# Cache and input layouts that need no transposes: one change to a two-layer inference kernel

## The chip, the cores and the metric

The kernel runs on one core of a Trainium2 chip, all in fp32. The metric is the time of one execution on the device in microseconds, the median of several runs. Engines: TensorE (PE; its weight loads are shown as PEld), VectorE (DVE), ScalarE (ACT), GpSimd (POOL), SyncE (SP). SP and POOL do little else than issue DMA.

## The reference

Two layers of one inference step of a hybrid decoder, for 288 rows: a prompt of 256 rows and 8 samples of 4 rows (each with 256 rows of past). D = 1024, 8 attention heads of 64 in two key/value heads, 4 mLSTM heads of 128. Layer 0 has a dense feed-forward part, layer 1 a mixture of 8 experts, two per row.

```
h = rmsnorm(x);  z = h @ w_in          # q, 3 k/v pairs, branch gates, u, o, i/f gates, channel gates
# A: sparse attention: compressed blocks + selected blocks + window, mixed by the branch gates
compress(kv): blocks of 32 rows, stride 16;  hid = gelu(einsum('bnlhd,lde->bnhe', blocks + pe, w1));  hid @ w2
s = q . kc + bias;  p = softmax(s)     # and likewise for the selected blocks and the window
# B: mLSTM: causal conv over u, q/k/v, exponential input gate i, sigmoid forget gate f, state C, n, m
x = x + (sigmoid gates merge A @ w_up_a, B @ w_up_b) @ w_out
x = x + ffn(rmsnorm(x))                # dense SwiGLU (layer 0), top-2 of 8 experts (layer 1)
outputs: y, new k/v rows, the window buffers, and the states C, n, m, conv
```

## The kernel before

One program per engine is written out by hand, in the order in which the engine runs it; engines wait for each other through semaphores. Most operands lie in one tile, `arena`, whose regions the kernel lays out itself and uses again and again (names such as `kvT2`, `C0`, `kTs`, `X_at` are offsets in it). SP loads weights into three ring slots, in an order written out and as slots come free; POOL issues the loads of caches and states, and the stores. Helpers: `mm` (L822) and `tr` (L826, a transpose on TensorE) make all matmuls, `copy` (L1521) and `fn` (L1518) most of ScalarE's work, L1924 VectorE's two-operand work. A matmul in fp32 leaves two records in the trace.

TensorE's order in a layer, as far as it bears on the change:

1. In layer 0 x and the small vectors come by rows and are transposed: 2 transposes of the vectors, 24 of x (8 column tiles of 128 by 3 row tiles), each tile evicted by ScalarE.
2. The q projection, the square sums of the norm; 4 transposes of the conv state; the kv projection (`KV_HALF` = 396 columns twice, in three products of rounded and residual parts); u and o projections.
3. Eight matmuls for the mLSTM's i and f gates (`if`, L957 to L961), 288 columns.
4. Compressed rows. The cache rows of the 8 samples and the prompt's own (written to the output `p_cmp` and loaded again, since a block wants 16 rows side by side) lie row by row in `cmpN`; 36 transposes turn them (L963 to L973), and `compressed()` has ScalarE and VectorE copy them by turns into `kvT2`, [2 (k/v), 8 r, 19 s, 16 y]. All 34 loads have one semaphore, `cmp_in`. Then 6 transposes of the prompt's keys.
5. `hid`: 32 matmuls of 285 columns, each of which reads `kvT2` as 19 x 15 columns.
6. `mqk` (mLSTM q and k), `kc` (the second compression matrix), gate tile 0 of 16 channel-gate tiles; compressed scores `cs`, 16 matmuls of 64 rows with a drain between the two key heads (L1032 to L1041); gate tile 1; two transposes `cx_t` of the probabilities.
7. The attention loop: scores, gate tile, `turn` (transposes of probabilities), values, for 8 heads. Toward its end `keys_turned` transposes the samples' past keys, 8 and 8 for the first four samples, later 16 for the others; ScalarE and VectorE evict them into `kTs`. Sample scores, probabilities and values follow between gate tiles.
8. mLSTM: one transpose of the state n (`nld`), then the heads, which read `C0`; up-projections and merge; 6 transposes of n and conv (L1305 to L1311), the output projection.

The lines of steps 4 and 5:

```
for s in range(9):
    ...
    for v in range(2):
        for h in range(KVH):
            o = (v * KVH + h) * P
            m = tr(ps[:, 4 + s % 2, o:o + P], x[:, v * KVH + h, :])
    m.then_inc(ct_pe.sem, 1)
...
        m = mm(ps[:, 6 + v, 0:285], cw1[:, v, j, :], kvT2[:, v, j % 8, :, j // 8:j // 8 + NC_BLK],
               j == 0, j == 15)
```

POOL's order in a layer: conv state, 32 loads of compressed rows (64 KB), m and n, then the stores of new rows, a copy of the window buffers from device memory to device memory (2 MB), the reload of `p_cmp` in two halves, the samples' gates through a scratch buffer, the samples' past keys and values (`swK`, `swV`), `C0`, the second four values, the state stores.

Of the kernel before, what the change touches and what calls it, by code (L numbers as in the profile page):

```python
# [20 lines left out]
P = 128  # L21
# [22 lines left out]
OFF_G = OFF_KV + 768  # L44
OFF_U = OFF_G + 24
OFF_O = OFF_U + 512
OFF_IF = OFF_O + 512
OFF_GA = OFF_IF + 8
OFF_GB = OFF_GA + D
KV_HALF = 396  # L50
# [141 lines left out]
def build(nc, a, outs):  # L192
    with ExitStack() as ctx:
# [50 lines left out]
        kv = take(3 * 792).rearrange("p (m c) -> p m c", m=3)  # L244
# [4 lines left out]
        cmpN = take(9 * 512, X_at).rearrange("p (s c) -> p s c", s=9)  # L249
# [7 lines left out]
        kvT2 = take(2 * 8 * 19 * 16, Y_at).rearrange("p (v r s y) -> p v r s y", v=2, r=8, s=19)  # L257
        swK = [take(2048, at).rearrange("p (r b g c) -> p r b g c", r=2, b=4, g=2) for at in (X_at, Y_at)]
        C0 = take(NB * MH * 129, Y_at).rearrange("p (b h e) -> p b h e", b=NB, h=MH)
        cvp_at = Y_at + 4096  # L260
        cvp = take(512, cvp_at)
        Z_at = pos[0]
        take(KD * N)
        kTs = take(2048, Z_at).rearrange("p (r b x) -> p r b x", r=2, b=4)
# [21 lines left out]
        nout = take(256, B_at + 2380)  # L286
        stmp = take(132, B_at + 2636)
        nsum = take(129, B_at + 2380)
        cvo = take(512, B_at)
# [11 lines left out]
        nld = take(P)  # L301
# [16 lines left out]
        KcT = take(144, ring0 + 1664).rearrange("p (s x) -> p s x", s=9)  # L318

        wif = take(288, ring0 + SLOT + 4096).rearrange("p (k n) -> p k n", k=KD)  # L320
# [3 lines left out]
        vrow = take(2 * P, ring0 + 2 * SLOT + 2720)  # L324
# [3 lines left out]
        xtok = take(3 * D, Z_at).rearrange("p (m c) -> p m c", m=3)  # L328
# [35 lines left out]
        mhigh = [alias(f"dense_high_{i}", 2048, Y_at + 2048 * i) for i in range(2)]  # L364
# [114 lines left out]
        def ev(name, per=1):  # L479
# [5 lines left out]
        s_xin, cb_in = ev("x_in"), ev("bias_constants_in", 16)  # L485
# [3 lines left out]
        w8_pe, vt_pe0, xt_pe, bias_pe, bs_pe = ev("setup_tensor", 15).steps(1, 1, 8, 4, 1)  # L489
        warm_ev, w8_ev, bs_ev = ev("setup_vector", 3).steps(1, 1, 1)  # L490
        vt_ev0, xt_ev, bias_ev = ev("setup_scalar", 13).steps(1, 8, 4)
        sq_ev, ss_pe0, var_ev, sd_ev, h_ev = ev("sq_done", KD), ev("sumsq_pe"), ev("var_done"), ev("std_done"), ev("h_done", KD)
        cvp_in, cmp_in = ev("conv_in", 16), ev("cmp_in", 16 * 34)
        q_pe, cv_pe, kv_pe, u_pe, o_pe, if_pe, ct_pe, kt_pe, hid_pe, mqk_pe, kc_pe = ev("mixer_tensor", 43).steps(
            4, 1, 8, 4, 4, 1, 9, 1, 2, 8, 1)
        xg_ev, q_ev, kv_ev, u_ev, cst_ev, uc_d, if_ev, qz_ev = ev("mixer_vector", 26).steps(8, 4, 6, 4, 1, 1, 1, 1)
        cv_ev, gs_ev, o_ev, uc_a, ct_a, kt_ev, lf_a, lf_a2, row_a, hid_ev, kc_a = ev("mixer_scalar", 19).steps(
            1, 1, 4, 1, 5, 1, 1, 1, 1, 2, 1)
        lf_d, ct_d, lf_d2, row_d, c_ev, mqk_ev, hidr_ev, kc_d = ev("compress_vector", 19).steps(1, 4, 1, 1, 2, 8, 1, 1)
# [6 lines left out]
        sw_in = ev("past_in", 28 * 16)  # L506
        skt_pe, skt_a, skt_d = ev("skt_pe", 8), ev("skt_evA", 4), ev("skt_evD", 4)
# [4 lines left out]
        m0_in, c0_in, n0_in = ev("m0_in", 16), ev("c0_in", 16), ev("n0_in", 16)  # L512
# [23 lines left out]
        cp_pe, om_pe, no_pe = ev("mlstm_out_tensor", 6).steps(1, 4, 1)  # L536
# [7 lines left out]
        st_kv, st_state = ev("st_kv", 16 * 12), ev("st_state", 16 * 8)  # L544
# [86 lines left out]
        def compressed(s, v):  # L631

            x = ps[:, 4 + s % 2, 256 * v:256 * v + 256]
            return kvT2[:, v, :, s:18:9, :], x.rearrange("p (h y r) -> p r h y", h=KVH, r=8)

# [184 lines left out]
        def _(pe):  # L820
# [61 lines left out]
            for l in range(2):  # L882
# [149 lines left out]
                for v in range(KVH):  # L1032
# [7 lines left out]
                    if v == 0:  # L1040
                        pe.drain()  # L1041
# [1851 lines left out]
```

## Time and profile before

| | |
|---|---|
| median of 3 runs | 1577.52 us (1575.74 to 1582.42) |
| span of the profiled execution | 1578.1 us |
| TensorE busy | 1552.6 us, 98% |
| weight loads, VectorE, ScalarE, GpSimd busy | 77%, 43%, 26%, 11% |
| mean granted TensorE clock | 0.992 |

The rows that the prediction rests on stand in a section below. The profiled execution has no time of its own beside its span; the runs are other executions of the same program. In the rows "x" is a count, `out<-in` names the tiles, the release of an idle time stands in brackets, and a clock of 1.00 is 2.4 GHz. Records of TensorE overlap, since matmuls are pipelined: the pace is the distance from one start to the next.

### The profile page before, as it was taken

How to read it: one execution, taken by the hardware profiler on the slowest of the kernel's cores; microseconds unless marked ns; L12 is line 12 of the kernel's file. 1: busy time of each engine (PE TensorE's matmuls, PEld its weight loads, DVE VectorE, ACT ScalarE, POOL GpSimd, SP SyncE). 2: the span in 40 equal slices, each digit the busy share in tenths (PEclk: the TensorE clock that was granted, in tenths of full speed). 3: DMA queues.
4: the chain of work that ended last, by engine and by line, in shares of the span. 5: the costliest groups of instructions: out<-in, count | busy, mean ns of one | idle time of the engine just before them, and what ended most of it. 6: DMA issues, size and time to landing. Idle time of an engine off the chain costs nothing.

```text
span 1578.1 us, 33276 instructions
## 1 busy us (share of the span) xinstructions
PE 1552.6 (98%) x13884; PEld 1218.2 (77%) x13884; DVE 685.9 (43%) x1617; ACT 407.1 (26%) x852; POOL 168.7 (11%) x239
## 2 busy tenths in 40 slices
PE   9999999999999999999999999999999999999998
PEld 6877776799999978777768477777777777777774
DVE  3563524776654266353364442324242331324235
ACT  3342433253433234343323101011111111010102
POOL 4231012200000043301320100000000000000000
PEclk9999999999999999999999999999999999999999
DMA  9749253555545296524349699999999999999993
GB/s 282 201 149 279 81 134 81 175 176 165 161 154 174 88 235 187 157 81 123 93 135 388 249 364 424 411 420 408 423 407 421 410 416 422 410 425 398 424 422 153
DMA packets 149774, 422.38 MB, mean 268 GB/s; under 512 B 15974, under 2 KB 109446, under 8 KB 124996
## 3 DMA queue, kind: packets, MB, share of 16 engines
q1 hardware_dynamic: 136768, 381.62, 64.9%
q0 software_dynamic: 12448, 38.45, 8.0%
q8 instruction: 109, 1.79, 0.5%
q10 hardware_dynamic: 420, 0.28, 0.1%
q14 instruction: 29, 0.24, 0.0%
HBM read 402.25 MB, written 22.19 MB: 269 GB/s over the span
## 4 chain that ended last, share of the span: by engine, by line
PE 95%; DVE 3%; DVEq 1%; issue 1%; ACT 0%
PE ps L822 92%; PE ps L826 3%; DVE arena L1924 2%; DVEq L2162 1%; DVE arena L2163 0%; DVE arena L2671 0%; DVE arena L2078 0%; ACT arena L1521 0%; ACT arena L1518 0%; DVEq L2172 0%; DVE arena L2069 0%; DVE arena L2068 0%; DVEq L2081 0%; DVE arena L2345 0%; DVE arena L2083 0%
## 5 line engine op out<-in xcount | busy, mean ns | idle before, releaser
L822 PE MATMUL ps<-arena 128*128 128x288 f32 (+17 forms) x2560 | 456.9, 357 | 7.5 <-DVE arena L1924 2.3
L822 PEld LDWEIGHTS ps<-arena 128*128 128x128 f32 (+8 forms) x2560 | 319.6, 166 | 128.3 <-issue 53.5
L822 PE MATMUL ps<-weights_in,item_rows 128*32 128x384 f32 (+1 forms) x4608 | 348.3, 450 | 0.0
L822 PEld LDWEIGHTS ps<-weights_in,item_rows 128*32 128x32 f32 x4608 | 282.0, 110 | 60.0 <-issue 8.2
L1924 DVE TENSOR_TENSOR arena<-arena,ps 96x384 f32<-96x384 f32 (+7 forms) x138 | 66.9, 518 | 466.8 <-ACT arena L1518 439.3
L1518 ACT ACTIVATE arena<-ps 32x384 f32<-32x384 f32 (+5 forms) x174 | 78.4, 451 | 646.9 <-PE ps L822 635.0
L822 PE MATMUL ps<-weights_in,gated 128*32 128x512 f32 x2040 | 240.5, 592 | 0.0
L822 PEld LDWEIGHTS ps<-weights_in,gated 128*32 128x32 f32 x2040 | 128.6, 110 | 79.9 <-issue 76.5
L2589 DVE STREAM_TRANSPOSE gated<-arena 32x192 f32<-32x192 f32 (+1 forms) x384 | 135.2, 352 | 7.7
L822 PE MATMUL ps<-weights_in,item_first 128*32 128x384 f32 x1536 | 132.6, 490 | 1.0 <-issue 0.8
L822 PEld LDWEIGHTS ps<-weights_in,item_first 128*32 128x32 f32 x1536 | 93.1, 111 | 37.2 <-issue 14.3
L1518 ACT ACTIVATE arena<-arena 128x128 f32<-128x128 f32 (+12 forms) x191 | 75.4, 409 | 125.9 <-DVE arena L1924 79.3
L1521 ACT ACTIVATE arena<-ps 128x512 f32<-128x512 f32 (+18 forms) x186 | 75.3, 446 | 123.9 <-PE ps L822 95.5
L822 PE MATMUL ps<-rows_high,ffn_high 128*128 128x288 f32 x352 | 104.6, 297 | 0.0
L822 PE MATMUL ps<-rows_low,ffn_high 128*128 128x288 f32 x352 | 103.8, 295 | 0.0
L822 PE MATMUL ps<-rows_high,ffn_low 128*128 128x288 f32 x352 | 103.5, 294 | 0.0
L1924 DVE TENSOR_TENSOR ffn_low<-ffn_in,ffn_high 128x2048 fp32r<-128x2048 f32 (+1 forms) x34 | 74.8, 2226 | 37.1 <-ACT ffn_high L1521 37.0
L1924 DVE TENSOR_TENSOR arena<-ps,arena 128x256 f32<-128x256 f32 (+8 forms) x104 | 42.5, 425 | 78.1 <-PE ps L822 74.4
L1521 ACT ACTIVATE ffn_high<-ffn_in 128x2048 fp32r<-128x2048 f32 (+1 forms) x34 | 62.0, 1854 | 30.8 <-PE ps L822 30.8
L826 PE MATMUL ps<-arena 128*128 128x128 f32 (+6 forms) x393 | 60.8, 282 | 6.8 <-DVE arena L1924 3.0
L822 PEld LDWEIGHTS ps<-rows_high,ffn_low 128*128 128x128 f32 x352 | 66.3, 188 | 0.0
L822 PEld LDWEIGHTS ps<-rows_low,ffn_high 128*128 128x128 f32 x352 | 66.1, 188 | 0.1
(216 smaller groups left out, 1583.0 us busy)
## 6 DMA issues: line engine op xcount, KB each, us to landing
weights_in<-in_moe_w SPq DMA_DIRECT2D x142, 1536.0 KB, 13.2
weights_in<-in_moe_w SPq DMA_DIRECT2D x48, 1024.0 KB, 12.8
ffn_in<-in_ffn_w SPq DMA_DIRECT2D x30, 1024.0 KB, 7.7
arena<-in_w_in SPq DMA_DIRECT2D x32, 384.0 KB, 4.0
arena<-in_w_out SPq DMA_DIRECT2D x16, 384.0 KB, 3.7
token_slots<-arena SPq DMA_DIRECT2D x13, 384.0 KB, 7.2
dense_in<-in_w_in SPq DMA_DIRECT2D x8, 594.0 KB, 6.9
arena<-in_cache_cmp POOLq DMA_DIRECT2D x64, 64.0 KB, 6.7
```

The lines of the kernel that those rows point to most:

```text
L822: return nc.tensor.matmul(out, lhsT, rhs, start=start, stop=stop)
L826: return nc.tensor.transpose(out, x, ident[0:k, 0:k])
L1518: return nc.scalar.activation(out, x, f, **kw)
L1521: return nc.scalar.activation(out, x, ACT.Copy, scale=scale)
L1924: return V.tensor_tensor(out, x, y, op)
L2162: dve.drain()
L2589: i = V.transpose(gT[c % 2][part, 0:CHW[c] // P, rows], gm[rows, 0:CHW[c]].rearrange("p (f x) -> p f x", x=P)[:, :, part])
```

## The change

The host hands the inputs over in the layout in which the stages read them, and takes two outputs in the layout in which they arise. In the kernel:

- x comes with columns on partitions (two loads of 590 KB), the small vectors come turned as well; the 26 transposes of the start and ScalarE's 9 evictions go. The loads of compressed rows in layer 0 wait for x instead of its last transpose.
- Conv state and n state come turned: 4 + 1 transposes a layer go; new n and conv are stored as they lie, so 6 more go, and ScalarE copies n at the end, after VectorE's last state step.
- The i and f gate columns stand among the columns of the kv projection (`KVW` = 804, `KV_HALF` = 402). Three transposes replace the 8 `if` matmuls.
- The compressed cache lies in device memory with the head dimension ahead of the rows, and is loaded in 16 loads of 128 KB straight into `kvT2`/`kvU`; 4 transposes stay, for the prompt's own rows, and two ScalarE copies. `kvT2` is now [38 s, 16 y, 8 r], so the columns of a `hid` matmul lie 8 floats apart. `hid` waits for the cache, the four transposes wait for the reload.
- Compressed scores take both key heads in one matmul, with a block-diagonal operand `KcB` (128 x 32), so 8 matmuls of 32 columns replace 16 of 15, and the drain goes.
- The samples' past keys come turned (`win_keys` and the first half of `cache_slc`); `keys_turned` goes with its 32 transposes and 8 evictions a layer. The keys of the second four are loaded after the o projection, those of the first four with their values after `hid`, `C0` after the second sample scores.

```
-KV_HALF = 396
+KVW = 804
+KV_I, KV_G, KV_F = 768, 772, 800
+KV_HALF = KVW // 2
...
-        kvT2 = take(2 * 8 * 19 * 16, Y_at).rearrange("p (v r s y) -> p v r s y", v=2, r=8, s=19)
+        kvT2 = take(38 * P, X_at).rearrange("p (s y r) -> p s y r", s=38, r=8)
+        kvU = take(36 * P, X_at + P).rearrange("p (u s x) -> p u s x", u=4, s=9)
...
-            sp.dma_start(xtok[:, 0:2, :], a["x_prompt"].rearrange("b (m p) c -> p (b m) c", p=P)).then_inc(s_xin.sem, 16)
-            sp.dma_start(xtok[0:NS, 2, :], a["x_sample"].rearrange("b t c -> (b t) c")).then_inc(s_xin.sem, 16)
+            for i in range(2):
+                sp.dma_start(xT[:, 4 * i:4 * i + 4, :], a["x"][:, 4 * i:4 * i + 4, :]).then_inc(x_in[i].sem, 16)
...
-            for k in range(KD):
-                if k >= 4:
-                    pe.wait_ge(xt_ev.sem, xt_ev.at(0, k - 3))
-                b = 4 + k % 4
-                for m in range(3):
-                    i = tr(ps[:, b, m * P:m * P + ROWS[m]], xtok[0:ROWS[m], m, k * P:k * P + P])
-                i.then_inc(xt_pe.sem, 1)
...
-                pe.wait_ge(cvp_in.sem, cvp_in.at(l))
-                for h in range(MH):
-                    m = tr(ps[:, 7, h * 24:h * 24 + 24], cvp[0:24, h * P:h * P + P])
-                m.then_inc(cv_pe.sem, 1)
...
-                pe.wait_ge(wl[1].sem, mixer_in(l, 4))
                 pe.wait_ge(u_ev.sem, u_ev.at(l))
-                for k in range(KD):
-                    m = mm(ps[0:36, 2, 0:N], wif[:, k, :], hT[:, k, :], k == 0, k == KD - 1)
-                m.then_inc(if_pe.sem, 1)
-
-                pe.wait_ge(cmp_in.sem, cmp_in.at(l))
-                for s in range(9):
-                    if s >= 2:
-                        taken = ct_a if s % 2 == 0 else ct_d
-                        pe.wait_ge(taken.sem, taken.at(l, s // 2))
-                    x = cmpN[:, s, :].rearrange("p (u x) -> p u x", u=4)
-                    for v in range(2):
-                        for h in range(KVH):
-                            o = (v * KVH + h) * P
-                            m = tr(ps[:, 4 + s % 2, o:o + P], x[:, v * KVH + h, :])
-                    m.then_inc(ct_pe.sem, 1)
+                pe.wait_ge(kv_ev.sem, kv_ev.at(l, 6))
+                for m in range(3):
+                    n = ROWS[m]
+                    i = tr(ps[0:36, 2, m * P:m * P + n], kv[0:n, m, KV_I:KV_F + MH])
+                i.then_inc(if_pe.sem, 1)
+
+                pe.wait_ge(s_xin.sem, s_xin.at(0, 32))
+                pe.wait_ge(cmpr_in.sem, cmpr_in.at(l))
+                for u in range(4):
+                    m = tr(ps[:, 4, u * P:u * P + P], cmpN[:, u * P:u * P + P])
+                m.then_inc(ct_pe.sem, 1)
...
+                pe.wait_ge(cmp_in.sem, cmp_in.at(l))
                 pe.wait_ge(ct_a.sem, ct_a.at(l))
-                pe.wait_ge(ct_d.sem, ct_d.at(l))
+                pe.wait_ge(if_ev.sem, if_ev.at(l))
                 for v in range(2):
                     for j in range(16):
-                        m = mm(ps[:, 6 + v, 0:285], cw1[:, v, j, :], kvT2[:, v, j % 8, :, j // 8:j // 8 + NC_BLK],
+                        m = mm(ps[:, 6 + v, 0:285], cw1[:, v, j, :], kvT2[:, 19 * v:19 * v + 19, j // 8:j // 8 + NC_BLK, j % 8],
                                j == 0, j == 15)
...
-                for v in range(KVH):
-                    for q in range(hq):
-                        for g in range(G):
-                            h = v * G + g
-                            m = mm(ps[:, 2 + q, h * 16:h * 16 + NC_BLK], qT[64 * v:64 * v + 64, g, q * P:q * P + P],
-                                   KcT[64 * v:64 * v + 64, 8, 0:NC_BLK])
-                        if v == 1:
-                            m.then_inc(cs_pe.sem, 1)
-                    if v == 0:
-                        pe.drain()
+                for q in range(hq):
+                    for g in range(G):
+                        both = ps[:, 2 + q, 0:P].rearrange("p (v g x) -> p v g x", v=KVH, g=G)[:, :, g, :]
+                        m = mm(both, qT[:, g, q * P:q * P + P], KcB)
+                    m.then_inc(cs_pe.sem, 1)
...
-                def keys_turned(t, first=0, end=16):
-
-                    for i in range(first, end):
-                        r, b, g = i // 8, (i // 2) % 4, i % 2
-                        m = tr(ps[:, 2 + i // 4, (i % 4) * P:(i % 4) * P + P], swK[t][:, r, b, g, :])
...
-                tr(ps[:, 6, 416:448], nld[0:NS, :]).then_inc(rt_pe.sem, 1)
+                i.then_inc(rt_pe.sem, 1)
...
-                    if d == 6:
-                        pe.wait_ge(cn_ev.sem, cn_ev.at(l))
-                        tr(ps[0:NS, 3, 0:P], C0[:, :, :, 128:129].rearrange("p b h e -> p (b h e)"))
-                        tr(ps[0:MH, 3, P:2 * P], Cp[:, :, 128:129].rearrange("p h e -> p (h e)"))
-                        for h in range(MH):
-                            m = tr(ps[0:27, 6, h * P:h * P + P], cstage[:, h, :])
-                        m.then_inc(no_pe.sem, 1)
                 pe.wait_ge(f_ev.sem, f_ev.at(l))
-                pe.wait_ge(no_ev.sem, no_ev.at(l))
+                pe.wait_ge(cn_ev.sem, cn_ev.at(l))
...
+                for v in range(KVH):
+                    copy(KcB[64 * v:64 * v + 64, 16 * v:16 * v + 16], ps[64 * v:64 * v + 64, 6, 128:144])
...
-                        src = pairs(page(l, "cache_cmp", b, g))
-                        for q in range(2):
-                            pool.dma_start(cmpQ[64 * g:64 * g + 64, b, :, q, :], src[:, q]).then_inc(cmp_in.sem, 16)
+                        src = page(l, "cache_cmp", b, g).rearrange("p (u x) -> p u x", u=4)
+                        pool.dma_start(kvU[:, :, b, 64 * g:64 * g + 64], src).then_inc(cmp_in.sem, 16)
...
+                pool.wait_ge(o_pe.sem, o_pe.at(l))
+                keys(1)
                 pool.wait_ge(hid_pe.sem, hid_pe.at(l))
-                second_four(swK[1], 0)
+                keys(0)
+                values(0)
...
-                pool.wait_ge(skt_pe.sem, skt_pe.at(l))
+                pool.wait_ge(ss_pe.sem, ss_pe.at(l))
                 pool.dma_start(C0[:, :, :, 0:MD].rearrange("p b h e -> p (b h) e"),
                                a["state_C"][l].rearrange("b h d e -> d (b h) e")).then_inc(c0_in.sem, 16)
                 pool.wait_ge(spv_pe.sem, spv_pe.at(l, 1))
-                second_four(swV, P)
+                values(1)
```

## Rows read from the trace of the kernel before

**Rows 1.** The page's part 4, the chain that ended last: shares.

```profile
PE 95%; DVE 3%; DVEq 1%; issue 1%; ACT 0%
```

**Rows 2.** Timeline of TensorE, layer 0: start, us, engine, line, tiles, count.

```profile
93.53 4.07 PE L822 MATMUL ps<-arena 128*36 128x288 f32 x16
97.53 1.09 PE L826 MATMUL ps<-arena 128*128 128x128 f32 x8
```

**Rows 3.** The same timeline at the start of the span.

```profile
10.71 6.42 PE L826 MATMUL ps<-arena 128*128 128x128 f32 x26
```

**Rows 4.** The timeline of SP's DMA issues at the start.

```profile
2.01 1.82 SPq L646 DMA_DIRECT2D arena<-in_w_in  x3
3.87 0.52 SPq L697 DMA_DIRECT2D arena<-in_const  x1
```

**Rows 5.** DMA issues of 0 to 43 us: count, size, median us to landing.

```profile
arena<-in_const SPq DMA_DIRECT2D x1, 952.0 KB, 12.7
...
arena<-in_w_in SPq DMA_DIRECT2D x1, 512.0 KB, 10.5
```

**Rows 6.** Stretch in the kv projection: length, TensorE busy (records), granted clock, DMA.

```profile
38.56:42.56 4.00, 4.00 (x24) 1.00 0.97 239
```

**Rows 7.** The same view of four stretches of layer 0.

```profile
93.53:105.23 11.70, 9.70 (x59) 1.00 0.35 107
105.23:120.67 15.44, 15.44 (x65) 1.00 0.53 137
129.74:142.01 12.27, 11.48 (x51) 0.72 1.08 321
132.28:139.11 6.83, 6.83 (x22) 0.50 1.05 311
```

**Rows 8.** The same view of two stretches of layer 1.

```profile
616.62:628.33 11.71, 9.71 (x59) 1.00 0.34 101
652.84:663.52 10.68, 9.89 (x52) 0.84 0.28 73
```

**Rows 9.** Timelines of POOL's queue in layer 0 and layer 1.

```profile
82.68 1.56 POOL L2734 DMA_DIRECT2D arena<-out_p_cmp  x2
...
97.83 0.72 POOL L2738 DMA_DIRECT2D arena<-gate_scratch  x1 [13.05 <-DMA gate_scratch<-arena]
...
620.33 0.72 POOL L2738 DMA_DIRECT2D arena<-gate_scratch  x1 [12.17 <-DMA gate_scratch<-arena]
```

**Rows 10.** The instructions that touch out_p_cmp, stores and reloads: us from issue to landing.

```profile
DMA to landing us min/median/max: 4.0/4.8/13.9
```

**Rows 11.** Timeline of ScalarE behind the transposes of layer 0.

```profile
98.22 0.66 ACT L1521 ACTIVATE arena<-ps 128x256 f32<-128x256 f32 x2 [1.70 <-PE ps L826]
```

**Rows 12.** Groups by form, 59.72 to 59.76 us: busy us, mean ns of one.

```profile
L822 PE MATMUL ps<-arena 128*128 128x60 f32 x1 | 0.4, 351 | 0.0
```

**Rows 13.** The same view, 129.75 to 129.79 us.

```profile
L822 PE MATMUL ps<-arena 64*128 64x15 f32 x1 | 0.3, 279 | 0.0
```

**Rows 14.** The same view, 230.44 to 230.48 us.

```profile
L822 PE MATMUL ps<-arena 128*128 128x128 f32 x1 | 0.4, 377 | 0.0
```

**Rows 15.** The same view, 59.7 to 60.8 us.

```profile
L822 PE MATMUL ps<-arena 128*128 128x60 f32 x8 | 1.1, 297 | 0.0
```

**Rows 16.** VectorE in the stretch of its chain: length, busy (instructions), clock.

```profile
133.32:138.94 5.62, 3.69 (x14) 0.50 1.03 302
```

**Rows 17.** Timeline of TensorE at the end of the attention loop of layer 0.

```profile
197.58 1.09 PE L826 MATMUL ps<-arena 128*128 128x128 f32 x8
```

**Rows 18.** Timeline of ScalarE there.

```profile
197.74 1.57 ACT L1521 ACTIVATE arena<-ps 128x512 f32<-128x512 f32 x3 [2.10 <-PE ps L822]
```

**Rows 19.** Timeline of POOL's queue from 200 us.

```profile
208.24 1.69 POOL L2776 DMA_DIRECT2D arena<-in_state_C  x1 [66.42 <-PE ps L826]
```

**Rows 20.** Timeline of TensorE at the first mLSTM head.

```profile
242.48 3.91 PE L822 MATMUL ps<-arena 4*128 4x288 f32 x16
```

**Rows 21.** Groups by form of TensorE, 61.49 to 61.55 us.

```profile
L822 PE MATMUL ps<-arena 32*128 32x15 f32 x1 | 0.3, 257 | 0.0
```

More of the change, by code:

```diff
@@ L300, in build @@
         gS = take(6).rearrange("p (m c) -> p m c", m=2)
-        nld = take(P)
+        nld = take(NS)
+        take(P - NS)
         ssum = take(12).rearrange("p (m h) -> p m h", m=3)
@@ L1182, in _ @@
                 gate_tile(12, 0)
+                pe.wait_ge(sv_in[0].sem, sv_in[0].at(l))
                 sample_values(0)
@@ L1585, in _ @@
                 fn(ucT[:, :, :], ucT[:, :, :], ACT.Silu).then_inc(uc_a.sem, 1)
-                for s in range(0, 9, 2):
-                    act.wait_ge(ct_pe.sem, ct_pe.at(l, s + 1))
-                    for v in range(2):
-                        dst, x = compressed(s, v)
-                        i = copy(dst, x)
-                    i.then_inc(ct_a.sem, 1)
+                act.wait_ge(ct_pe.sem, ct_pe.at(l))
+                for v in range(2):
+                    i = copy(kvU[:, 2 * v:2 * v + 2, 8, :],
+                             ps[:, 4, 256 * v:256 * v + 256].rearrange("p (h x) -> p h x", h=KVH))
+                i.then_inc(ct_a.sem, 1)
                 act.wait_ge(kt_pe.sem, kt_pe.at(l))
@@ L1653, in _ @@
                     copy(oNT[:, :, q * P:q * P + P], ps[:, q, :].rearrange("p (g x) -> p g x", g=G)).then_inc(on_ev.sem, 1)
-                def keys_turned(t):
-                    for i in range(2):
-                        act.wait_ge(skt_pe.sem, skt_pe.at(l, 4 * t + i + 1))
-                        copy(kTs[:, 0, 2 * i:2 * i + 2, :], ps[:, 2 + i, :].rearrange("p (b x) -> p b x", b=2)
-                             ).then_inc(skt_a.sem, 1)
                 def sample_exp(t):
@@ L2755, in _, with keys @@
-                window(swK[0], 0, 0)
-                window(swV, 0, P)
-                def second_four(dst, o):
-                    for b in range(4, 8):
-                        for g in range(2):
-                            pool.dma_start(dst[:, 0, b - 4, g, :], page(l, "cache_slc", b, g)[:, o:o + P]).then_inc(sw_in.sem, 16)
-                    window(dst, 1, o)
+                def keys(t):
+                    for b in range(4):
+                        for g in range(2):
+                            pool.dma_start(kTs[t][:, 0, b, P * g:P * g + P], page(l, "cache_slc", 4 * t + b, g)[0]
+                                           ).then_inc(sk_in.sem, 16)
+                    pool.dma_start(kTs[t][:, 1, :, :], a["win_keys"][l, 4 * t:4 * t + 4].rearrange("b p x -> p b x")
+                                   ).then_inc(sk_in.sem, 16)
@@ new lines, in values @@
+                def values(t):
+                    for b in range(4):
+                        for g in range(2):
+                            pool.dma_start(swV[:, 0, b, g, :], page(l, "cache_slc", 4 * t + b, g)[1]).then_inc(sv_in[t].sem, 16)
+                    pool.dma_start(swV[:, 1, :, :, :].rearrange("p b g c -> p (b g) c"),
+                                   a["cache_win"][l][4 * t:4 * t + 4, :, P:2 * P].rearrange("b (g p) c -> p (b g) c", p=P)
+                                   ).then_inc(sv_in[t].sem, 16)
@@ L2891 @@
     r = run_bass_kernel_spmd(nc, [feeds], core_ids=[0])
-    return tuple(r.results[0]["out_" + n].reshape(s) for (n, _), s in zip(OUTS, RETURN_SHAPES))
+    y = {n: r.results[0]["out_" + n] for n, _ in OUTS}
+    n = by_dim(y["n"].reshape(2, P, NS + MH))
+    conv = y["conv"].reshape(2, P, MH, NB + 1, 3).transpose(3, 0, 4, 2, 1)
+    y["s_n"], y["p_n"] = n[:, 0:NS], n[:, NS:NS + MH]
+    y["p_conv"], y["s_conv"] = conv[0], conv[1:].transpose(1, 0, 2, 3, 4)
+    return tuple(y[n].reshape(s) for n, s in RETURN_SHAPES.items())
```

238 lines of the change are left out of this document (90 added, 148 removed).

## The prediction

> **What bounds the kernel now.** I read first the chain of work that ended last: 95% of it is TensorE, 3% VectorE [rows 1]. So an edit is worth what it takes from or adds to TensorE's own row of instructions, and the few places where TensorE waits. Then, around each edit, the timeline of TensorE with the releaser of every gap; a table of stretches, with the granted clock, for what each stage takes; and the queue of POOL, which issues the cache loads that the change moves. What the reader is to see: since one engine is the bound nearly everywhere, small instructions count one by one, and a load that is hidden today can become the wait. My unit for a transpose comes from the timeline: eight back to back take 1.09 us with the last one's end [rows 2], some 0.11 us each.
>
> **The start (layer 0).** Out go 26 transposes that stand from 10.71 to 17.1 [rows 3], where the q projection begins. But that needs its weights, issued from 2.01 to 3.83, the last 512 KB landing 10.5 us after issue, near 14, and its second group needs the constants, issued at 3.87 and landing 12.7 us later, near 17 [rows 4, 5], the time at which the projection begins today. x itself stays ahead of both in the queue, with as many bytes. The most that can be gained is the 3.3 us between the weights' landing and 17.1; the most that can be lost is some 1.5 us, if the cache loads, which no longer wait for the transposes, make the constants' 12.7 us an eighth longer. I take −0.5: what follows is tied to landings that don't move. The four conv transposes a layer are 0.4 us by the unit; in layer 0 they are in the 0.5, in layer 1 they are −0.4.
>
> **Gate columns in the kv projection.** Its 96 matmuls of 396 columns a layer come every 0.18 us (22 in 4.00 us, the two cut by its edges left out [rows 6]); six columns more are 1.5%, 0.27 us, with the short 32-row matmuls 0.32: +0.65 for both layers. Out go the 16 records of `if`, from 93.53 to 97.53 [rows 2]; in come three transposes of 0.11 us.
>
> **Compressed rows.** Today gates, 36 transposes and the 6 of keys are a stage of 11.70 us in layer 0 and 11.71 in layer 1, with TensorE idle for 2.0 us of it, for the evictions [rows 7, 8]. After the change TensorE has 13 transposes there, and something else is late: the reload of the prompt's own rows, queued on POOL behind the stores and a 2 MB window copy. It is issued at 82.68 [rows 9]; the later of its halves lands up to 13.9 us after its issue [rows 10], near 97.4, and the next entry of the queue leaves at 97.83 [rows 9]. In layer 1 the next entry leaves at 620.33 [rows 9], so the landing is near 619.6. Today the gate matmuls hide this wait. So in layer 0: 3.9 us to the landing, 0.5 of transposes, and two ACT copies, which begin 0.7 us after the transposes do and take 0.66 (98.22 [rows 11]), against which the key transposes run: hid begins at 5.55 instead of 11.70, −6.15. In layer 1: 3.0 to the landing, 4.7 in all, −7.0. Together −13.15. Bounds: −18.6, if nothing waits for the reload (2.4 us of work a layer); −7, if it lands 3 us later in each.
>
> **The hid matmuls.** Today their moving operand is 19 pieces of 15 columns that lie side by side; with the cache loaded straight into place, column follows column at 8 floats, 32 bytes. They are 64 records a layer and take 15.44 us [rows 7], 241 ns each, 0.84 ns a column. Does the step cost? The nearest row is a bias matmul whose 60 columns lie 16 floats apart. First of its series it takes 351 ns [rows 12]; 15 columns side by side, likewise first, 279 [rows 13], and 128 side by side 377 [rows 14]. The two last give 0.87 ns a column, so 60 side by side would take 318; the strided one has (351 − 279)/45 = 1.6 ns for each further column, nearly twice. At 1.6 a record is 285 × 1.6 = 456 ns, 216 more; times 64 that is +13.8 us a layer, +27.6 in all. Bounds: 0, if a step of half that row's is read at full pace; +37, from eight such strided records in 1.1 us [rows 15]: 0.35 for the first, 0.11 for each further one, 1.85 ns a column if reading were all of it. I take the row's 1.6, as it is the only strided row of this width.
>
 At exactly half the pace, my estimate from that page, this term would be +30 instead of +27.6. The strided row agrees in size.
>
> **Compressed scores.** This stage, from the scores to the attention loop, is 12.27 us in layer 0 at a mean clock of 0.72, with half the clock (1.2 GHz) granted from 132.28 to 139.11, behind the second half of the 32 short matmuls [rows 7]; in layer 1 it is 10.68 us at 0.84 [rows 8]. After: 16 records of 32 columns, half of today's, for both heads at once, some 1.9 us, the first half of the queries after 1.0. Then VectorE's chain of maxima and sums, 5.6 us [rows 16], is longer than gate tile 1 (16 records of 288 columns, 3.9 us as the 16 of `if`) and sets the end: 1.0 + 5.6 + 0.4 for two transposes + 0.7 for ACT's copy behind them = 7.65 us. So −4.6 and −3.0, together −7.6. The two small ACT copies of the block-diagonal operand lie under gate tile 0, 3.9 us; uncovered they would cost some 1.2 us in all. Bounds: −4, if half clock stays; −9.5, if the chain starts with the first matmuls.
>
> **Sample keys.** Out go 32 transposes a layer, 8 + 8 + 16. The 8 at 197.58 stand beside ACT's copies of the probabilities (197.74, 1.57 us [rows 17, 18]), for which the values wait anyway: I count nothing for them. The 8 and the 16 are 2.6 us by the unit, −5.2 for both layers; bounds −3.5 (the first 8 covered too) to −7.0 (all three count). Keys come earlier, after the o projection and after hid. The load of C0 comes later, after the second scores, by some 5 us; it is issued at 208.24 [rows 19], and the heads that read it begin at 242.48 [rows 20], so it is hidden. It would cost from a delay of 20 us on.
>
> **Small ones.** The n transpose: −0.2 in both layers. The six transposes before the output projection: −1.3. The wait for VectorE's last state step that stands in their place is covered by the up matmuls ahead of it.
>
> **Sum.** −0.5 − 0.4 + 0.65 − 13.15 − 7.6 − 5.2 − 0.2 − 1.3 = −27.7 us, against +27.6 for hid: 0, or +2.3 with exactly half the pace. On the profiled span of 1578.1 us that is 1578 to 1580; the median of the runs lies 0.6 below the span. I say 1579. A measurement of this kernel tells about 0.5%, 7.9 us, from no change.
>
> **Rivals.**
> 1. The step of 32 bytes costs nothing, or a third. For it: in a 32-row matmul of the same bias stage 15 columns, also 16 floats apart, take 257 ns [rows 21], no more than the 279 of 15 neighbours; and the only row that shows a cost has twice the step. Against: 15 columns may be too few to show a pace. Time: 1578.1 − 27.7 = 1550; with a third of the cost 1560. Chance 0.30, of which 0.24 for the first.
> 2. Slower: TensorE, idle for 3 us for the reload and then fed at half pace in hid, is granted 1.2 GHz behind it, as it is today behind the short score matmuls [rows 7]. The place is what follows hid: mqk, kc and gate tile 0, 9.07 us between 120.67 and 129.74 [rows 7]. A dip as long as today's, 6.83 us, costs half of that, 3.4 us a layer: 1580 + 7 = 1587; with the bound of 1.85 ns alone it is 1588. It decides from 6 us above the sum. For it: the clock does fall in this kernel behind thin work. Against: hid's records are long, and the 2.0 us of gaps in today's stage left the clock at 1.00. Chance 0.10.
> 3. The sum as it stands: 0.60. Its own range is 1570 to 1586, from the bounds of the reload (−5.5, +6.2) and the smaller ones of scores and start.
>
> The range reaches to the first rival, whose 0.24 can't be left out, and to the second: 1547 to 1589. Faster by over 0.5% (below 1569.6): 0.33, the first rival and 0.03 of the sum; slower (above 1585.4): 0.11, the second and 0.01 of the sum; within: 0.56.
>
> **What the profile will show.** If I am right: hid's records at 456 to 475 ns from one to the next, some 29 to 30 us a layer; a gap of about 3 us ahead of the four transposes, ended by a DMA; the score stage at 7.7 us and full clock; no wait at C0. I am wrong if hid stays at 15.4 us (then 1550), if the clock falls behind hid, or if a load of keys or values, now in another order on POOL, shows as a gap of several us.

## The result, and the profile after

The changed kernel takes 1585.49 us (median of 6 runs, 1585.14 to 1591.34), the kernel before 1578.12 in the same sessions: ratio 1.0052, interval 1.0036 to 1.0067, 7.4 us slower. That is inside the stated range (1547 to 1589), 6.5 us above the stated time, and on the border, 1585.4, between the two cases "within 0.5%" (0.56) and "slower" (0.11). The profiled execution of the changed kernel took 1591.3 us, with a span of 1589.6, 6 us more than the median; where those 6 us lie is told below.

The stages of the changed kernel, layer 0: length, TensorE busy (records), granted clock, DMA. In order: the stage of gates and compressed rows, `hid`, the compressed scores, the attention loop with the samples, the mLSTM heads up to the output projection.

```profile
90.95:96.96 6.01, 2.58 (x15) 0.84 0.64 196
96.96:129.86 32.90, 32.90 (x65) 0.98 0.11 32
138.86:146.05 7.19, 6.27 (x36) 1.00 1.06 307
146.05:231.68 85.63, 82.05 (x578) 1.00 0.56 164
231.68:313.94 82.26, 79.39 (x446) 0.92 0.34 99
```

Layer 1, and as last row all that follows its mixer:

```profile
624.10:630.95 6.85, 2.73 (x16) 0.75 0.59 182
630.95:663.85 32.90, 32.90 (x65) 0.95 0.10 32
672.85:680.04 7.19, 6.27 (x35) 1.00 0.45 127
680.04:765.69 85.65, 82.06 (x579) 1.00 0.41 119
765.69:841.73 76.04, 73.18 (x446) 1.00 0.37 107
841.73:1589.60 747.87, 739.49 (x8580) 1.00 0.96 391
```

The first three of each answer to [rows 7, 8]. For the last ones the kernel before has these:

```profile
142.01:229.35 87.34, 85.61 (x610) 1.00 0.47 129
229.35:305.68 76.33, 73.93 (x454) 1.00 0.37 107
827.18:1578.10 750.92, 741.25 (x8580) 0.99 0.95 389
```

The rows show one large loss and many small gains. `hid` went from 15.44 to 32.90 us in each layer: +34.9 us together. It has 64 records, so one takes 32.90/64 = 514 ns, 1.80 ns for each of its 285 columns. Against it, gates and compressed rows give back 5.7 and 4.9 us, the scores 5.1 and 3.5, the attention loop 1.7 twice. The heads are 0.3 us shorter in layer 1, and 5.9 longer in layer 0 of this execution, where the granted clock is 0.92 in the mean.

What TensorE waits for ahead of `hid`, layer 0 and layer 1:

```profile
90.95 0.51 PE L813 MATMUL ps<-arena 128*36 128x128 f32 x3
94.89 2.14 PE L813 MATMUL ps<-arena 128*128 128x128 f32 x10 [3.43 <-DMA arena<-out_p_cmp]
```

```profile
628.73 2.29 PE L813 MATMUL ps<-arena 128*128 128x128 f32 x10 [4.12 <-DMA arena<-out_p_cmp]
```

The waits of 3.43 and 4.12 us for the reload of the prompt's rows are those that the prediction placed there.

### The profile page after: what moved, and what is told of

Its sections match the earlier page's. It is cut to its first block, busy times and chain, and to the rows that moved or that the text cites. A ratio compares the mean times of both kernels' runs of the same rounds, so it can differ in the third digit from the quotient of the medians.

```text
span 1589.6 us, 32745 instructions
## 1 busy us (share of the span) xinstructions
PE 1553.0 (98%) x13650; PEld 961.3 (60%) x13650; DVE 675.0 (42%) x1595; ACT 393.3 (25%) x820; POOL 158.4 (10%) x219
## 4 chain that ended last, share of the span: by engine, by line
PE 89%; DVE 4%; DMA 3%; POOL 1%; SPq 1%; DVEq 1%; issue 1%; ACT 1%; ACTq 0%
PE ps L809 87%; DVE arena L1846 2%; PE ps L813 2%; DMA arena<-out_p_cmp 2%; SPq L696 1%; DVEq L2077 1%; DMA arena<-bias_scratch 1%; POOL out_s_win L2633 1%; DVE arena L2078 0%; DMA bias_scratch<-arena 0%; DVE dense_low L1846 0%; ACT dense_high L1457 0%; DVE arena L2577 0%; ACT arena L1454 0%; ACT arena L1457 0%
## 5 line engine op out<-in xcount | busy, mean ns | idle before, releaser
L809 PE MATMUL ps<-arena 128*128 128x288 f32 (+16 forms) x2496 | 480.0, 373 | 12.3 <-ACT arena L1457 3.4
L809 PEld LDWEIGHTS ps<-arena 128*128 128x128 f32 (+4 forms) x2496 | 315.9, 168 | 161.7 <-issue 90.3
L809 PE MATMUL ps<-weights_in,item_rows 128*32 128x384 f32 (+1 forms) x4608 | 335.0, 450 | 0.0
L809 PEld LDWEIGHTS ps<-weights_in,item_rows 128*32 128x32 f32 x4608 | 149.8, 110 | 187.4 <-issue 155.8
L809 PE MATMUL ps<-weights_in,gated 128*32 128x512 f32 x2040 | 224.4, 592 | 0.0
L809 PEld LDWEIGHTS ps<-weights_in,gated 128*32 128x32 f32 x2040 | 66.2, 110 | 144.3 <-issue 143.1
L809 PE MATMUL ps<-weights_in,item_first 128*32 128x384 f32 x1536 | 126.8, 490 | 0.0
L809 PEld LDWEIGHTS ps<-weights_in,item_first 128*32 128x32 f32 x1536 | 49.9, 111 | 76.0 <-issue 75.7
L1457 ACT ACTIVATE arena<-ps 128x512 f32<-128x512 f32 (+13 forms) x147 | 61.0, 450 | 110.4 <-PE ps L809 98.0
L809 PEld LDWEIGHTS ps<-rows_high,ffn_high 128*128 128x128 f32 x352 | 65.9, 187 | 0.1
```

The lines of the kernel that those rows point to most:

```text
L809: return nc.tensor.matmul(out, lhsT, rhs, start=start, stop=stop)
L1457: return nc.scalar.activation(out, x, ACT.Copy, scale=scale)
```

## The experiments

**1. The same change, read side by side.** Within a block the device-memory order of the compressed cache becomes r, then column, so that one r's columns lie in pieces of 8.

```
-        kvT2 = take(38 * P, X_at).rearrange("p (s y r) -> p s y r", s=38, r=8)
+        kvT2 = take(38 * P, X_at).rearrange("p (s g r y) -> p s g r y", s=38, g=2, r=8)
...
-   m = mm(ps[:, 6 + v, 0:285], cw1[:, v, j, :], kvT2[:, 19 * v:19 * v + 19, j // 8:j // 8 + NC_BLK, j % 8], j == 0, j == 15)
+   o = 1 - j // 8
+   if j == 0:
+       mm(ps[:, 6 + v, 0:1], cw1[:, v, j, :], kvT2[:, 0, 1, 0, 0:1], True, False)
+   m = mm(ps[:, 6 + v, o:o + 304], cw1[:, v, j, :], kvT2[:, 19 * v:19 * v + 19, :, j % 8, :], False, j == 15)
...
-        "cache_cmp": cmp_kv.transpose(0, 1, 4, 7, 5, 6, 2, 3).reshape(2, n_phys, P, 256),
+        "cache_cmp": cmp_kv.transpose(0, 1, 4, 7, 5, 6, 3, 2).reshape(2, n_phys, P, 256),
```

> The changed kernel with its compressed cache in another order: within a block the rows that one hid matmul reads lie side by side in pieces of 8 (columns 8g to 8g+7 of one r), so all 16 columns of each of the 19 pieces are read, 304 in place of 285, and the second half of the products lands one column further left. Nothing else is changed. If the step of 32 bytes is what the changed kernel loses by: hid falls from 32.9 us a layer to about 16.3 (64 records of 304 columns at 0.84 ns, 255 ns), and the time from 1585.5 to about 1552. If hid is slow for another reason (the key loads that now run beside it, or the clock), it stays above 25 us and the time above 1570. In between (1552 to 1558) if the low clock that now falls on hid's first records, and costs nothing while reading sets the pace, then costs up to 3.4 us a layer.

Measured: 1562.53 us, 0.9905 of before (0.9885 to 0.9926), 23 us below the changed kernel. `hid` and the heads of both layers:

```profile
97.30:116.84 19.54, 19.54 (x67) 0.85 0.17 54
...
619.00:637.12 18.12, 18.12 (x67) 0.92 0.19 58
219.35:301.56 82.21, 79.35 (x446) 0.92 0.35 100
```

`hid` is 19.54 and 18.12 us; its second half, at full clock, goes at 8.27 us for 32 records, 258 ns. So the step was the loss. The time missed the 1552 to 1558. The half clock behind the wait for the reload (mean clock 0.85 and 0.92 here) now costs TensorE time, as the forecast allowed for; beyond that the profiled execution lost 6 us in the heads of layer 0 (82.21 us), and all four runs have a mean clock of 0.990 or less.

**2. The kernel before with the step alone.** First by one edit that leaves the data where they were, so that `hid` reads misplaced values:

```
+        kvS = take(38 * P, Y_at).rearrange("p (s y r) -> p s y r", s=38, r=8)
...
-    m = mm(ps[:, 6 + v, 0:285], cw1[:, v, j, :], kvT2[:, v, j % 8, :, j // 8:j // 8 + NC_BLK],
+    m = mm(ps[:, 6 + v, 0:285], cw1[:, v, j, :], kvS[:, 19 * v:19 * v + 19, j // 8:j // 8 + NC_BLK, j % 8],
```

> The kernel before, with one line changed: hid reads the same region with its columns 8 floats apart (it reads other elements than it should, so hid is computed from misplaced values). If the step alone is the price, whatever was loaded how and when: hid goes from 15.4 to about 32.8 us a layer at 511 ns a record, and the time from 1578 to about 1612.5. If it needs the loads of the changed kernel beside it, hid stays near 15.4 us and the time near 1578.

Measured: `hid` as expected, the time not.

```profile
107.69:140.44 32.75, 32.75 (x64) 1.00 0.22 65
648.12:680.88 32.76, 32.76 (x65) 1.00 0.24 65
```

The time was 1709.4 us, since misplaced values send rows to other experts: the page counts 5184 records of `item_rows` where before has 4608. The total tells nothing; the two rows do. To have the total too, the evictions were made to put the rows down in the changed order:

```
-            return kvT2[:, v, :, s:18:9, :], x.rearrange("p (h y r) -> p r h y", h=KVH, r=8)
+            return kvT2[:, v, s:18:9, :, :], x.rearrange("p (h y r) -> p h y r", h=KVH, r=8)
...
-    m = mm(ps[:, 6 + v, 0:285], cw1[:, v, j, :], kvT2[:, v, j % 8, :, j // 8:j // 8 + NC_BLK],
+    m = mm(ps[:, 6 + v, 0:285], cw1[:, v, j, :], kvT2[:, v, :, j // 8:j // 8 + NC_BLK, j % 8],
```

> The kernel before, all transposes and loads as they were, but its evictions put the compressed rows down in the order of the changed kernel (column, then r), so that hid reads columns 8 floats apart; values are the right ones. If the step alone is the price: hid 32.8 us a layer in place of 15.4, the time 1578 + 34.7 = 1613, less up to 2 us if evictions into neighbouring columns are quicker. If the price hangs on what else the changed kernel does: well below 1600.

Measured: 1613.4 us, ratio 1.0215 (1.0185 to 1.0246), as expected to the microsecond.

```profile
106.17:138.93 32.76, 32.76 (x65) 1.00 0.22 65
646.61:679.37 32.76, 32.76 (x65) 1.00 0.22 65
862.81:1611.00 748.19, 739.53 (x8580) 1.00 0.96 391
```

None of the changed loads stands beside `hid` here. The price hangs on the step alone.

**3. Four steps in one kernel.** The changed kernel, `hid` with a step of 1 and 2 floats in layer 0, of 16 and 4 in layer 1.

```
+    step = ((1, 2), (16, 4))[l][v]
+    x = kvT2[:, 19 * v, 0:NC_BLK, 0]
+    x = bass.AP(x.tensor, x.offset + j % 8, [x.ap[0], [P, 19], [step, NC_BLK]])
+    m = mm(ps[:, 6 + v, 0:285], cw1[:, v, j, :], x, j == 0, j == 15)
```

> The changed kernel, with hid's moving operand read at four steps, each for 32 records of 285 columns (hid is computed from misplaced values): layer 0 first half 1 float, second half 2 floats; layer 1 first half 16 floats, second half 4. If only one access in a line of 16 bytes is slow: 241 ns a record at step 1, between 241 and 300 at step 2, 511 at step 4 and at step 16 alike. If the price grows with the distance: step 4 well below 511, step 16 well above it. If the step has nothing to do with it: 511 throughout.

The kernel computes `hid` from misplaced values, so its time (1572.14 us, one run) tells nothing; the stretches do. They hold records at steps 1, 2, 16 and 4 (the counts take in records cut at an edge):

```profile
100.57:104.30 3.73, 3.73 (x16) 1.00 0.24 70
106.55:114.33 7.78, 7.78 (x32) 1.00 0.13 51
612.82:627.72 14.90, 14.90 (x32) 0.91 0.22 70
628.24:643.59 15.35, 15.35 (x32) 1.00 0.00 0
```

Per record, start to start: 249 ns at step 1 (3.73 us for 15), 259 at step 2 (7.78/30), 481 at step 16 (14.90/31), 512 at step 4 (15.35/30). So the price comes whole between 2 and 4 floats and does not grow with the distance; a step of 16 is even 6% cheaper than 4, or than the 8 of experiment 2. The Trainium skill ("SBUF — State Buffer", Specifications (TRN2)) has lines of 16 bytes that want two hits each: step 2 (two hits) and step 4 (one) agree with that. The Trainium skill ("SBUF — State Buffer", Door 1: The DMA port swizzle) holds a stride of up to 4 fp32 to be free; here a step of 4 floats costs all of it (512 ns), and the measurement decides. The stretch at step 16 lies in part at half clock (0.91 in the mean) and goes at one pace throughout, 478 to 483 ns a record, as `hid` of the changed kernel does. At step 1 a record takes 474 ns at half clock. So the two prices do not add: a record takes the longer of the two, and behind the price of the step the low clock costs nothing.

**4. Waits ahead of `hid`.** In the side-by-side kernel the reload was issued ahead of the 2 MB window copy:

```
+                for q in range(2):
+                    pool.dma_start(cmpQ[:, :, q, :], src[:, q]).then_inc(cmpr_in.sem, 16)
                 pool.dma_start(outs["s_win"][l, :, 0:PAST - TS, :], a["cache_win"][l, :, TS:PAST, :]).then_inc(st_win.sem, 16)
-                for q in range(2):
-                    pool.dma_start(cmpQ[:, :, q, :], src[:, q]).then_inc(cmpr_in.sem, 16)
```

> The kernel of the first experiment, and POOL issues the copy of the window buffers (2 MB, device memory to device memory) behind the reload of the prompt's compressed rows instead of ahead of it. If that copy delays the reload: the gaps of 3.4 and 4.1 us ahead of the four transposes close to under 0.5, with them the low clock on hid's first records, and the time falls by 7 to 12 us against the first experiment, to about 1543. If the reload waits for its own store and for landings that the copy doesn't delay, the gaps stay and the time is that of the first experiment.

Measured: 1557.79 us, ratio 0.9891 (0.9866 to 0.9916), 4.7 off. Landings of stores and reloads in the changed kernel, then here:

```profile
DMA to landing us min/median/max: 4.2/4.6/13.7
```

```profile
DMA to landing us min/median/max: 3.6/4.3/4.7
```

13.7 became 4.7 us: the copy was what held the reload. But the time is far above the 1543 forecast. The clock still falls on the first records of `hid` (507 ns from one to the next, where 256 is the pace at full clock), and the wait moved on to ScalarE, whose copies of the compressed blocks stand behind a Silu with its table load:

```profile
94.94 1.57 PE L809 MATMUL ps<-arena 128*128 128x1 f32 x5 [2.23 <-ACT arena L1460]
```

Putting the copies ahead of the Silu, in this kernel and in the changed one (there with the early reload too):

```
-                act.wait_ge(uc_d.sem, uc_d.at(l))
-                fn(ucT[:, :, :], ucT[:, :, :], ACT.Silu).then_inc(uc_a.sem, 1)
                 act.wait_ge(ct_pe.sem, ct_pe.at(l))
                 ...
                 i.then_inc(ct_a.sem, 1)
+                act.wait_ge(uc_d.sem, uc_d.at(l))
+                fn(ucT[:, :, :], ucT[:, :, :], ACT.Silu).then_inc(uc_a.sem, 1)
```

> The side-by-side cache, the reload ahead of the window copy, and ScalarE copies the four compressed blocks ahead of the Silu over the conv output (with its table load), which in the kernel with the early reload held them for 2.2 us. The gap ahead of hid should close to under 0.4 us in both layers: 3.7 us off the kernel with the early reload, 1554, and down to 1551 if the half clock on hid's first records goes with the gap. Rival: the clock falls on hid or on the mLSTM heads just as long without the gap; then no lower than 1554.

> The changed kernel (hid with its step of 32 bytes) with the same two moves: reload ahead of the window copy, copies ahead of the Silu. If a wait of TensorE is worth its length: the stage ahead of hid falls from 6.0 and 6.85 us to some 2.4, the time by 8 us to 1577.5. If the half clock that now falls on hid costs nothing there, because reading sets the pace, no more than that; against the first experiment the same moves should give the clock's share on top.

Both missed. 1556.14 us (0.9870, 0.9844 to 0.9896), no gain to speak of; and 1588.67 (1.0064, 1.0039 to 1.0090), no faster than the changed kernel (1.0052, 1.0036 to 1.0067), where 8 us were forecast. The stage ahead of `hid` was 4.5 to 4.9 us in both. By the code, the copies' event is counted behind the Silu's on one semaphore, so that `hid` went on waiting for the Silu: that ended at 95.38 us in the first of the two, and `hid` began at 95.64. The profile names a copy of VectorE there, which ended at about the same time and for which `hid` does not wait. In the changed kernel the 3.7 us that the two stages did give back were lost again where the clock falls:

```profile
91.04:95.66 4.62, 1.78 (x16) 1.00 0.79 279
617.83:622.36 4.53, 1.77 (x15) 1.00 0.76 253
...
230.24:307.68 77.44, 74.58 (x447) 0.98 0.37 105
756.97:835.79 78.82, 75.96 (x447) 0.96 0.35 102
```

Heads at 77.4 and 78.8 us instead of 76.0; and the other runs of this kernel, at a mean clock of 0.987 to 0.989, are 4 us longer than this profiled one. Why the low clock is set off more often here is not settled.

With the events counted in the right order, and VectorE's position columns ahead of its convolution:

```
-        cv_ev, gs_ev, o_ev, uc_a, ct_a, kt_ev, lf_a, lf_a2, row_a, hid_ev, kc_a = ev("mixer_scalar", 15).steps(
+        cv_ev, gs_ev, o_ev, ct_a, uc_a, kt_ev, lf_a, lf_a2, row_a, hid_ev, kc_a = ev("mixer_scalar", 15).steps(
...
-                pe.wait_ge(if_ev.sem, if_ev.at(l))
+                pe.wait_ge(cst_ev.sem, cst_ev.at(l))
```

> The side-by-side cache, the early reload and the copies ahead of the Silu, with what still held hid in the kernel that had these moves taken away: the copies' event is counted ahead of the Silu's on their common semaphore (it was counted behind it, so hid waited for the Silu all the same), and VectorE writes the position columns before its convolution, so that hid needs no event from behind it. If waits ahead of hid are worth their length: the stage ahead of hid 2.2 us in place of 4.9, 5 us off, about 1551. If the time that they save comes back as half clock in the mLSTM heads: no lower than 1555, with the heads at 78 to 82 us in one of the layers.

Measured: 1549.66 us, ratio 0.9824 (0.9809 to 0.9839), as forecast.

```profile
91.18:93.57 2.39, 1.98 (x18) 1.00 0.64 239
93.57:110.25 16.68, 16.68 (x69) 1.00 0.38 123
600.68:603.07 2.39, 1.99 (x17) 1.00 0.65 234
212.76:290.50 77.74, 74.87 (x447) 0.98 0.37 105
```

The stage is 2.39 us, and `hid` runs at full clock, 16.68 us, in both layers. What the two moves of events did apart from each other was not tried. The heads stand at 77.74 and 77.69 us, 1.7 above their 76.04 at full clock: that is what experiment 6 goes after.

**5. The short score matmuls and the clock.** The kernel before with the change's compressed scores alone (the diff of `KcB` above), and the changed kernel with the old ones:

> The kernel before with the compressed scores of the change alone (both key heads in one matmul, the block-diagonal operand, no drain). By the prediction's term: the stage 7.65 us in place of 12.27 and 10.68, the half clock in it gone, the time 7.6 us shorter, about 1570.5. Rival: the half clock is not tied to these matmuls and falls elsewhere; then the stage gains only 3.0 to 3.5 us a layer at full clock and the total about 4 to 6, with a low clock as long as before in another place.

> The changed kernel with the compressed scores of before (32 records of 15 columns, a drain between the two key heads); all else as changed. If the short matmuls draw the half clock to themselves and spare the mLSTM heads: the score stage 10.7 to 12.3 us in place of 7.2, at half clock in part, the heads 76.0 us in both layers in every run, and the time within 3 us of the changed kernel's 1585.5, although the stage is 7 us longer in the two layers. If the clock in the heads has nothing to do with the scores: 7 to 8 us slower, 1593.

Measured: 1576.28 us for the first, ratio 0.9979 (0.9962 to 0.9996); 1601.38 for the second, ratio 1.0141 (1.0121 to 1.0160), 16 us above the changed kernel. Score stage and heads in both layers, first kernel, then second:

```profile
128.49:135.95 7.46, 6.26 (x35) 1.00 1.07 316
652.84:660.25 7.41, 6.26 (x35) 1.00 0.42 112
223.29:305.78 82.49, 80.09 (x453) 0.92 0.34 99
747.60:825.62 78.02, 75.61 (x454) 0.98 0.36 106
```

```profile
138.94:151.21 12.27, 11.48 (x51) 0.72 1.08 324
678.42:690.69 12.27, 11.48 (x52) 0.72 0.33 101
236.85:319.12 82.27, 79.40 (x447) 0.92 0.35 99
776.32:858.58 82.26, 79.39 (x447) 0.92 0.34 99
```

In the first the stage gains what was forecast, 4.8 and 3.3 us, and the profiled execution loses 7.9 us in the heads, so that the time falls by some 2 to 3 us and not by 7.6. Two of its 12 runs, at a mean clock of 0.995 and 0.996, took 1569 us, 6 below the two runs of before at 0.995: there most of the term shows. My idea that the clock only changes places, from the scores to the heads, fell with the second kernel: there it is low in both, in both layers, and the time lies above both cases of the forecast.

**6. The thin place in the heads.** In the profiles where the clock falls in the heads, it falls 51 to 52 us behind their start, at the 12 transposes of the heads' outputs, which stand between short matmuls of 32 rows and a gap of 0.66 us (the profile names no releaser for it). In the changed kernel, layer 0:

```profile
281.14 2.55 PE L813 MATMUL ps<-arena 128*128 128x128 f32 x12
284.36 1.30 PE L809 MATMUL ps<-arena 128*128 128x288 f32 x2 [0.66 <-issue]
```

In the kernel of 1549.66 us the first state update was put behind the transposes:

```
-                state_update(0)
                 pe.wait_ge(cp_ev.sem, cp_ev.at(l))
...
                     i.then_inc(om_pe.sem, 1)
+                state_update(0)
```

> The kernel of the first entry, and in the mLSTM part the first state update (6 records of 32 rows) comes behind the 12 transposes of the heads' outputs instead of ahead of them, so that it fills TensorE's wait of 0.66 us behind them. By length alone: 0.7 us a layer, 1.3 in all. If the half clock there is set off by this thin stretch with its wait: the heads lose their 13.7 us of half clock, and the time falls by up to 6 us more. If the transposes now wait for the head outputs instead: no gain.

Measured: 1545.43 us (1542.87 to 1546.10), ratio 0.9791 (0.9778 to 0.9805), the fastest of the study, 40 us below the changed kernel.

```profile
212.95:288.03 75.08, 72.88 (x446) 1.00 0.38 109
719.09:795.98 76.89, 74.53 (x447) 0.98 0.36 105
```

In layer 0 the heads are at full clock, and 0.96 us below the 76.04 of before the move: that is its length. In layer 1 the clock still fell, 51 us behind the start, though the gap is filled. So the move helps, but that the gap sets the clock off is not shown.

The same move in the kernel before:

> The kernel before, with only the first state update moved behind the 12 transposes of the heads' outputs. If in the kernel before the clock falls in the heads in some executions (its profile shows none there, but its runs lie between 1573 and 1584 us), the move should give more than its length, 3 to 5 us, and the spread of the runs should shrink. If the clock never falls there before the change: 1.3 us by length, 1576.5, with the same spread.

Measured: 1577.22 us against 1580.64 for 17 runs of before on that chip, ratio 0.9983 (0.9967 to 1.0000).

```profile
226.29:301.66 75.37, 73.63 (x453) 1.00 0.38 108
```

By its length the move gives 0.96 us a layer here too (76.33 before). The 12 runs lie between 1572.7 and 1578.4, those of before between 1572.8 and 1583.6, 8 of them above 1581 with a mean clock of 0.990 or less; that group is gone. This speaks for a low clock in the heads of the old kernel too, in some of its executions, and so for something that the change did not bring; no profile of the unchanged old kernel caught it there, so it is argued and not shown. Over the 54 runs of before that have a clock on record, time and mean granted clock go together (correlation −0.98), 1.3 us for each 0.001.

## Why the prediction came out as it did

- **The hid term was mis-sized, and it is the whole difference.** The step of the prediction that failed is "(351 − 279)/45 = 1.6 ns for each further column ... +13.8 us a layer, +27.6 in all". Measured: 1.80 ns, +17.5 a layer, +34.9; 7.3 us more, against 7.4 us of slowdown. The mechanism, the count of records and the direction were right. The price came from the first record of a series of 60 columns, with a step of 16. The runs show 1.69 ns for 16, so the length of a single record gave too little, and 1.80 for 4 and 8, so a step of 16 is cheaper than the 8 that was to be priced. Each makes about half of the miss.
- **The bound of 1.85 ns** came out nearer by luck. The eight records from which it was taken follow each other at 0.11 us, but so do eight transposes of 128 neighbouring columns [rows 2], and so do the records of 15 columns in the old kernel's scores (129.87, 129.98, 130.09 us). That pace is not one of reading, and could not price a step.
- **The range.** The sum's own range reached to 1586 for a reload that lands late, not for a dearer step. That the time lies in it is luck too; the 1588 for 1.85 ns a column stood beside the second rival.
- **The other terms**: −27.7 stated. From result and step, 7.4 − 34.9 = −27.5, but by luck, through errors that cancel. Term by term, in the profiles:

| term, both layers | stated | measured |
|---|---|---|
| start, conv, kv projection | −0.3 | −3.4 |
| gates and compressed rows | −13.15 | −10.6 |
| compressed scores | −7.6 | −8.6 |
| sample keys | −5.2 | −3.4 |
| n and output transposes | −1.5 | −0.3 (layer 1, doubled −0.6) |

- **Start.** The prediction took 0.5 us, since it thought the q projection tied to the landing of the constants near 17 us. It began at 13.45 and ran without a gap, behind VectorE; before, it began at 17.06. The kv projection began 4.0 us earlier (34.27 for 38.27), of which TensorE then waited 1.37 for the position-bias copies. The q projection before, then after, and that wait:

```profile
17.06 20.93 PE L822 MATMUL ps<-arena 128*128 128x288 f32 x80
```

```profile
13.45 21.19 PE L809 MATMUL ps<-arena 128*128 128x288 f32 x80 [2.50 <-DVE arena L1912]
...
41.92 1.98 PE L809 MATMUL ps<-arena 128*128 128x512 f32 x4 [1.37 <-DMA arena<-bias_scratch]
```

- **Compressed rows.** The stages took 6.0 and 6.85 us, not 5.55 and 4.7. In layer 0 the reload landed 3.9 us after the stage's start, as stated; in layer 1 after 4.6, where I had read 3.0 off the old kernel's next queue entry; and what follows it took 2.1 and 2.2 us, not 1.7. (The 0.7 and 0.66 us that the prediction names behind the landing add up to 1.4, not to its 1.7.)
- **Sample keys.** Of the 24 transposes that I counted, 8 stood beside ScalarE's copies of the probabilities too, as did the 8 of [rows 17] that I left out. TensorE now waits at these two places, 0.83 and 1.23 us where it had some 0.9 us of transposes at each; the 16 further on gave their length. That is the bound of −3.5:

```profile
199.32 1.12 PE L813 MATMUL ps<-arena 128*128 128x128 f32 x8 [0.83 <-ACT arena L1457]
...
202.91 3.45 PE L809 MATMUL ps<-arena 128*64 128x128 f32 x28 [1.23 <-ACT arena L1457]
```

- **End.** The six transposes went, and the wait for VectorE behind them grew from 1.08 to 1.54 us, so 0.65 us of transposes bought 0.2. The prediction had held that wait covered by the up matmuls.
- **First rival (the step is free)**: wrong, by experiments 1 to 3. Its argument, 15 strided columns at no cost, was too short a series to show a pace, as said.
- **Second rival (low clock behind hid)**: the time lies near its 1587, and above the line from which it was to decide, but the mechanism is not the one that ran. The clock fell not behind `hid` but ahead of it, around the wait for the reload, and reached over its first records (0.84 and 0.98 in layer 0, 0.75 and 0.95 in layer 1; mqk at full clock). There it is free, since the step costs more. In the side-by-side kernel the same low clock costs 2.9 and 1.4 us (19.54 and 18.12 against 16.68).
- The last row of the kernel before, 750.92 us, is 2.6 to 2.7 us above the same stage in three other profiles with that stage unchanged (748.2 in experiment 2's second kernel), so 3 us of what the two profiles differ by there is that execution's, and 5.9 us in the heads of layer 0 is the other's.
- **What held besides**: the gap ahead of the four transposes, ended by a DMA, and the score stage at full clock. No load of `C0`, keys or values became a wait: the only DMAs for which TensorE waits in the changed kernel are the reload (7.5 us in all) and the position bias (1.4).

## What to carry to other kernels

A layout that spares transposes is paid wherever an operand is then read with a step: look at the innermost step of each matmul's moving operand before counting the instructions that go. Price it from a series whose records are long enough that reading sets their pace; here records of 60 columns were not, as they came at the 0.11 us of records of 15. The two can be had together: the cheapest repair here kept the load in one piece and reordered rows within a block of the cache, so that 8 columns lie side by side. When work that hid a load or a copy goes, price what becomes late next, one by one: here the reload, then ScalarE's queue, then the order in which two events were counted.

## What the runs showed that was not expected

- The moving operand's step is free at 1 and nearly so at 2 floats (259 against 249 ns a record of 285 columns), full price at 4 and 8 (512), and slightly less at 16 (481).
- Matmuls that read with a step of 8 floats run at the same pace at half clock: in `hid` of the changed kernel both stretches of 32.90 us are equal to 0.01 us, at a mean clock of 0.98 and of 0.95. Read side by side, the same stage took 19.54 and 18.12 us at 0.85 and 0.92, and 16.68 at full clock.
- Nearly the whole spread of the old kernel's runs, 1572.8 to 1584.3 us, goes with the granted clock. Filling one wait of 0.66 us behind thin matmuls took 4.2 us off, 1.9 of it by length, and the spread from 5.5 to 3.2 us, in five runs of each kernel.
